# Later columns of w_ada as 24 pieces of 512 KB through a ring of seven, and x reloaded behind them

**Trace summary.** One profiled execution on the slowest core, in us unless ns is written; L12 is line 12 of the kernel. 1 busy time (PEld: TensorE's weight loads), 2 busy tenths in 40 slices (PEclk: granted clock), 3 DMA queues, 4 the chain that ended last, 5 costly groups with the idle time before them and its releaser, 6 DMA issues.

```text
span 947.2 us, 13596 instructions; the slowest of 8 cores (936.0 to 947.2 us)
## 1 busy us (share of the span) xinstructions
PE 881.6 (93%) x4565; PEld 412.3 (44%) x4565; DVE 442.1 (47%) x828; ACT 310.0 (33%) x467; POOL 48.8 (5%) x89
## 2 busy tenths in 40 slices
PE   1478989999899899999999999999999999999995
PEld 0133434444344344444444444444444444444484
DVE  2844745666775557664854523212333332112354
ACT  3443466556322322222653211111114111111143
POOL 0321010000000000000000000000000000001001
PEclk9989999999999999999999999999999999999998
DMA  8964456642457464445054554334555763435222
GB/s 270 288 184 134 91 120 114 126 118 46 110 174 192 159 183 99 113 88 125 12 111 101 123 112 102 58 62 70 97 98 125 150 139 68 75 62 98 56 89 90
DMA packets 43635, 109.78 MB, mean 116 GB/s; under 512 B 4784, under 2 KB 27568, under 8 KB 37808
## 3 DMA queue, kind: packets, MB, share of 16 engines
q0 software_dynamic: 7776, 48.34, 28.7%
q1 hardware_dynamic: 35248, 60.05, 20.6%
q10 hardware_dynamic: 544, 0.52, 0.2%
HBM read 140.33 MB, written 8.39 MB: 157 GB/s over the span
## 4 chain that ended last, share of the span: by engine, by line
PE 78%; DMA 11%; DVE 4%; issue 3%; ACT 2%; SPq 1%; DVEq 0%; POOL 0%; ACTq 0%; POOLq 0%
PE ps L473 76%; DMA arena<-wada 8%; PE ps L525 2%; DMA arena<-w 2%; DMA arena<-xc 1%; DVE arena L924 1%; DMA arena<-cb 1%; DVE ps L1042 1%; DVE arena L993 1%; DVE arena L997 0%; SPq L1335 0%; ACT L689 0%; ACT L654 0%; DVE arena L917 0%; SPq L1327 0%
## 5 line engine op out<-in xcount | busy, mean ns | idle before, releaser
L473 PE MATMUL ps<-arena 128*128 128x512 bf16 (+1 forms) x3989 | 834.8, 372 | 48.5 <-DVE arena L906 16.6
L473 PEld LDWEIGHTS ps<-arena 128*128 128x128 bf16 x3989 | 391.5, 98 | 491.0 <-issue 66.2
L1111 DVE TENSOR_TENSOR arena<-ps,arena 128x512 bf16<-128x512 f32 x88 | 60.9, 692 | 208.3 <-PE ps L473 178.1
L796 ACT ACTIVATE arena<-ps 128x512 f32<-128x512 f32 x88 | 52.2, 595 | 200.7 <-PE ps L473 200.6
L818 ACT ACTIVATE arena<-arena 128x512 f32<-128x512 f32 (+1 forms) x40 | 21.8, 544 | 123.2 <-DVE arena L1139 123.2
L1139 DVE SCALAR_TENSOR_TENSOR arena<-ps,arena 128x512 f32<-128x512 f32 (+1 forms) x40 | 25.7, 643 | 70.5 <-PE ps L473 70.1
L1042 DVE SCALAR_TENSOR_TENSOR ps<-arena 128x256 f32<-128x256 f32 x96 | 41.4, 432 | 27.4 <-DMA arena<-wada 20.8
L1248 POOL DMA_DIRECT2D arena<-w x33 | 17.5, 531 | 572.1 <-PE ps L473 502.8
L757 ACT ACTIVATE arena<-ps,arena 128x512 f32<-128x512 f32 x32 | 22.0, 687 | 64.4 <-PE ps L473 39.8
L762 ACT ACTIVATE arena<-ps,arena 128x512 f32<-128x512 f32 x32 | 22.0, 687 | 50.4 <-PE ps L473 47.5
L1083 DVE SCALAR_TENSOR_TENSOR arena<-ps,arena 128x512 f32<-128x512 f32 x32 | 24.0, 749 | 18.9 <-PE ps L473 18.8
(11 more groups left out here) (81 smaller groups left out, 407.3 us busy)
## 6 DMA issues: line engine op xcount, KB each, us to landing
arena<-w POOLq DMA_DIRECT2D x33, 1024.0 KB, 8.8
arena<-wada SPq DMA_DIRECT2D x96, 128.0 KB, 2.9
arena<-wd POOLq DMA_DIRECT2D x16, 704.0 KB, 6.6
arena<-arena SPq DMA_DIRECT2D x64, 130.0 KB, 3.0
arena<-xc SPq DMA_DIRECT2D x8, 1024.0 KB, 10.4
arena<-wada SPq DMA_DIRECT2D x16, 512.0 KB, 17.3
arena<-xc SPq DMA_DIRECT2D x4, 2048.0 KB, 11.1
outT<-arena SPq DMA_DIRECT2D x26, 256.0 KB, 3.0
```

Of the source, the lines that this page charges most:

```text
L473: mm = e.matmul(out, lhsT=lt, rhs=rh, start=(i == 0), stop=(i == n - 1))
L796: e.activation(out=sg[i], in_=psum("gg", j, r), func=AF.Silu).then_inc(*sig_of("silu_g", ("sg", j, r), ("freed", "gg", j, r)))
L1111: e.tensor_tensor(out=ff(j, r), in0=psum("gv", j, r), in1=sg[i], op=ALU.mult).then_inc(*sig_of("ff_out", ("ff", j, r), ("freed", "gv", j, r)))
```

**Starting point.**

| what | before |
|---|---|
| time, median of 3 runs | 951.19 us |
| profiled execution: time, span of the slowest core (core 7) | 949.0 us, 947.2 us |
| spans of the eight cores | 936.0 to 947.2 us |
| TensorE matmul busy | 881.6 us, 93% |
| VectorE, ScalarE busy | 442.1 us (47%), 310.0 us (33%) |
| chain that ended last: TensorE, DMA, VectorE | 78%, 11%, 4% |
| of it DMA of w_ada into SBUF | 8% |

**Computes.**

```python
c_act = jax.nn.silu(c)                              # (8, 1024)
mod = c_act @ w_ada + b_ada                         # 6 parts of 1024 columns
sh1, sc1, gt1, sh2, sc2, gt2 = split(mod, 6)
h = rmsnorm(x, g1) * (1 + sc1) + sh1
p = h @ w_in                                        # conv_in, sc_in, gate_in
u = silu(layernorm(dwconv31(glu(conv_in)))) ; y_a = u @ conf_w_out
v = g_b * dwconv3(g_c * v)                  ; y_b = v @ sc_w_out
x = x + gt1 * ((sigmoid(gate_a) * y_a + sigmoid(gate_b) * y_b) @ w_o)
h2 = rmsnorm(x, g2) * (1 + sc2) + sh2
x = x + gt2 * ((silu(h2 @ w_g) * (h2 @ w_u)) @ w_down)
out = rmsnorm(x, final_g)                           # x: 2048 positions x 1024 channels a core
```

**Patch.** The 96 quarters become 24 whole pieces, one for a column group. They go through seven buffers in the region of x, which is free once the last convolution has read the shifted copy; the silu(c) that they are multiplied with is loaded whole, once, into the same region, in place of two halves. One piece is multiplied in each step of the background, in place of up to three quarters, straight into its column of `mod`; the additions of the quarters go away, and the discarded product goes to SBUF in place of PSUM. Blocks 0 to 2 of x come behind the last piece and wait until `mod` is done; block 3, which does not overlap the ring, is put before the first gate unit.

```diff
+NBG, NRING = 24, 7
     def bg_dma():
-        c = bg["dma"]
-        if c >= len(bg_list) or c - bg["dot"] >= 3:
-            return
-        if c == 48:
-            s.append(("bg_c", 1))
...
+        if bg["dma"] < NBG:
+            s.append(("bg_dma", bg["dma"]))
+            bg["dma"] += 1
+    def bg_start():
+        s.append(("bg_c",))
+        for _ in range(NRING):
+            bg_dma()
     def bg_step():
-        n = min(3, bg["dma"] - bg["dot"])
...
-        for _ in range(n):
+        if bg["dot"] < NBG:
             s.append(("bg_dot", bg["dot"]))
             bg["dot"] += 1
-        for _ in range(3):
             bg_dma()
+            if bg["dot"] == NBG:
+                s.append(("bg_end",))
+                s.extend([("xr", r) for r in range(3)])
...
     conv(3)
-    bg_step()
+    bg_start()
     for r in range(NR):
         sc(3, r)
         if r > 0:
             bg_step()
     flush()
+    s.append(("xr", 3))
     s.append(("load", "w8", 6, "B"))
     for m in range(KD):
         for r in range(NR):
             s.append(("gate", m, r))
             bg_step()
-        if m < NR:
-            s.append(("xr", m))
         if m in (1, 3, 5):
             s.append(("load", "w8", 7 + m // 2, "AB"[(m // 2) % 2]))
-    for _ in range(8):
-        bg_step()
...
-        cactH = f32ap(O_H1, 512)
-        ringG = [f32ap(O_H1 + 2048, 256), f32ap(O_H2, 256), f32ap(O_H2 + 1024, 256)]
-        modq = f32ap(O_H2 + 2048, 96)
+        cactG, junkG, ringG = f32ap(0, 1024), f32ap(4096, 1024), ring32(8192, NRING, 1024)
...
             def bg_dot(c):
-                w.wait_ge(*at("mm_m2", 3))
-                e.scalar_tensor_tensor(out=bank[7][:, 0:256], in0=ringG[i], scalar=1.0, in1=cactH[:, q * 256:(q + 1) * 256],
-                                       op0=ALU.mult, op1=ALU.mult, accum_out=modq[:, idx:idx + 1]).then_inc(
-                    *sig_of("bg_dve", ("bg_dot", c)))
+                e.scalar_tensor_tensor(out=junkG, in0=ringG[i], scalar=1.0, in1=cactG, op0=ALU.mult, op1=ALU.mult,
+                                       accum_out=mod[:, 16 + c:17 + c]).then_inc(*sig_of("bg_dve", ("bg_dot", c)))
...
+            def bg_c():
+                for r in range(NR):
+                    w.wait_ge(*at("xsh", r))
+                e.dma_start(out=cactG, in_=cb_d).then_inc(*landed("d_bgc", ("bg_c",)))
             def bg_dma(c):
-                if c >= 3:
-                    w.wait_ge(*at("bg_dot", c - 3))
-                off = n * 1024 + h * 512 + q * 256
-                e.dma_start(out=ringG[c % 3], in_=wada_d[:, off:off + 256]).then_inc(*landed("d_bg%d" % (c % 3), ("bg", c)))
+                w.wait_ge(*at("mm_cv", 3, 3))
+                if c >= NRING:
+                    w.wait_ge(*at("bg_dot", c - NRING))
+                e.dma_start(out=ringG[c % NRING], in_=wada_d[:, (16 + c) * 1024:(17 + c) * 1024]).then_inc(
+                    *landed("d_bg%d" % (c % NRING), ("bg", c)))
             def x_again(r):
-                w.wait_ge(*at("xsh", 3))
-                w.wait_ge(*at("mm_cv", 3, 3))
                 w.wait_ge(*at("t1b", 3, 3))
                 w.wait_ge(*at("mm_m2", 3))
+                if r < 3:
+                    w.wait_ge(*at("mod2"))
                 e.dma_start(out=xs[:, r * 4096:(r + 1) * 4096], in_=xc_d[r]).then_inc(*landed("d_xr%d" % r, ("xr", r)))
```

More of the change, by code:

```diff
@@ L76, in _order @@
     pend = []
-    bg_list = [(h, n, q) for h in (0, 1) for n in range(16, 40) for q in (0, 1)]
-    bg = {"dma": 0, "dot": 0, "init": False, "fin": False, "step": 0, "half1": 0, "pending": False, "silu": 0}
+    bg = {"dma": 0, "dot": 0}
     def step():
@@ L106, in bg_dma @@
     def bg_dma():
-        c = bg["dma"]
-        if c >= len(bg_list) or c - bg["dot"] >= 3:
-            return
-        if c == 48:
-            s.append(("bg_c", 1))
-            bg["half1"], bg["pending"] = bg["step"], True
-        bg["dma"] += 1
-        s.append(("bg_dma", c))
-    def bg_step():
[L117 to L122, removed]
-            for _ in range(3):
[L124 to L128, removed]
-        n = min(3, bg["dma"] - bg["dot"])
-        if bg["dot"] >= 48 and (bg["pending"] or bg["step"] < bg["silu"] + 2):
-            n = 0
-        for _ in range(n):
+        if bg["dma"] < NBG:
[5 more added lines that the diff above has]
+            bg_dma()
+    def bg_step():
+        if bg["dot"] < NBG:
             s.append(("bg_dot", bg["dot"]))
             bg["dot"] += 1
-        for _ in range(3):
             bg_dma()
-        if bg["dot"] >= len(bg_list):
-            bg["fin"] = True
-            s.append(("bg_end",))
+            if bg["dot"] == NBG:
+                s.append(("bg_end",))
+                s.extend([("xr", r) for r in range(3)])
     s.append(("open",))
@@ L340 @@
         LOAD_AFTER[_k, _i] = [LAST_USE[_all[_all.index((_k, _i, _s)) - 1][:2]]]
-BG = [(h, n, q) for h in (0, 1) for n in range(16, 40) for q in (0, 1)]
 SC_SLOT = "EAB"
@@ L744, in sc_v, with bg_silu @@
                              scale=vcol(C_SCW + j * 3 + 2)).then_inc(*sig_of("sc_act", ("acc0", j, r)))
-            def bg_silu(h):
-                w.wait_ge(*at("bg_c", h))
-                e.activation(out=cactH, in_=cactH, func=AF.Silu).then_inc(*sig_of("bg_silu", ("cactH", h)))
+            def bg_silu():
+                w.wait_ge(*at("bg_c"))
+                e.activation(out=cactG, in_=cactG, func=AF.Silu).then_inc(*sig_of("bg_silu", ("cactG",)))
             def gate(m, r):
@@ L872, in _ @@
                     sc_v(*a)
-                elif kind == "bg_silu":
-                    bg_silu(*a)
+                elif kind == "bg_c":
+                    bg_silu()
                 elif kind == "gate":
@@ L1026, in sc_b @@
                     *sig_of("sc_dve", ("v", j, r), ("freed", "sc_b", j, r)))
-            def bg_zero():
-                e.memset(modq, 0.0).then_inc(*sig_of("bg_dve", ("modq0",)))
             def bg_dot(c):
-                h, n, q = BG[c]
-                i = c % 3
-                idx = (h * 24 + (n - 16)) * 2 + q
+                i = c % NRING
                 w.wait_ge(*at("bg", c))
-                w.wait_ge(*at("cactH", h))
+                w.wait_ge(*at("cactG"))
                 if c > 0:
                     w.wait_ge(*at("bg_dot", c - 1))
-                else:
-                    w.wait_ge(*at("modq0"))
-                w.wait_ge(*at("mm_m2", 3))
-                e.scalar_tensor_tensor(out=bank[7][:, 0:256], in0=ringG[i], scalar=1.0, in1=cactH[:, q * 256:(q + 1) * 256],
-                                       op0=ALU.mult, op1=ALU.mult, accum_out=modq[:, idx:idx + 1]).then_inc(
-                    *sig_of("bg_dve", ("bg_dot", c)))
-            def bg_end():
[L1047 to L1054, removed]
+                e.scalar_tensor_tensor(out=junkG, in0=ringG[i], scalar=1.0, in1=cactG, op0=ALU.mult, op1=ALU.mult,
+                                       accum_out=mod[:, 16 + c:17 + c]).then_inc(*sig_of("bg_dve", ("bg_dot", c)))
+            def bg_end():
+                w.wait_ge(*at("bg_dot", NBG - 1))
                 e.tensor_tensor(out=mod[:, 16:40], in0=mod[:, 16:40], in1=vecs[:, C_BADA + 16:C_BADA + 40], op=ALU.add).then_inc(
@@ L1207, in _ @@
                     sc_b(*a)
-                elif kind == "bg_zero":
-                    bg_zero()
                 elif kind == "bg_dot":
@@ L1425, in _ @@
                 elif kind == "bg_c":
-                    bg_c(*a)
+                    bg_c()
                 elif kind == "bg_dma":
```

**Estimate beforehand.** The prediction took TensorE to bound the kernel from conv(3) on, interrupted by w_ada work: 6.5 us of idle plus 1.5 to 2 of clock, less 0.5, is 8 us off 951.2; forecast 943.5 us, range 938.5 to 949.5.

**After the run.** Faster: a run takes 0.8% less time than it did.

| what | before | after |
|---|---|---|
| time | 951.19 us | 941.6 us (941.19 to 943.08) |
| profiled execution: time, span of the slowest core (core 7 in both) | 949.0 us, 947.2 us | 941.53 us, 939.7 us |
| spans of the eight cores | 936.0 to 947.2 us | 934.9 to 939.7 us |
| VectorE busy | 442.1 us | 429.1 us |
| chain: TensorE, DMA; of it DMA of w_ada | 78%, 11%; 8% | 83%, 6%; 3% |

The ratio of the times is 0.992, with a 95% interval of 0.9897 to 0.9943: a gain of 0.8%, about 7.5 us, clear of the measurement's uncertainty. The two profiled executions differ by 7.5 us as well; the 9.6 us between the two medians is more than the ratio bears out.

The account below looks back on a forecast made before the run.

Parts of the forecast that it names:

- The main cause: Gate stage, 245 to 330 us: dots before gate operations wait for pieces asked one step earlier; TensorE idles 6.5 us.
- The sum: Whole kernel: idle TensorE and clock won, less a late piece, take 8 us off 951.2 us, giving 943.5 us.
- 6.5 us of idle: TensorE between 245 and 330 us: idle time lost to the w_ada work, to be won back.
- 1.5 to 2 us of clock: Behind the idle, TensorE's granted clock read 0.95 for 30 us; 1.5 to 2 us to be won back.
- 0.5 us for a late piece: Background pieces of w_ada after the change: about 0.5 us taken off the gain for one landing late.
- The dots: VectorE background: 24 whole dots of 1.25 us take 30 us in place of 55, worth nothing by themselves.
- x: Behind the last piece: three blocks start about 352 us, need some 33 us, in time for w_o near 408.
- The second half of c: Gate stage, 290 to 330 us: named with the w_ada pieces among TensorE's interruptions, with no size of its own.
- The burst: At 220 us, 4 MB on eight cores delays gate weights due at 242; 10 us delay would give 955 us.

**Why the prediction was right, point by point.**

**The main cause.** The prediction said that TensorE idled in the gate stage because VectorE's dots stood in front of the gate operations and waited for pieces of w_ada asked for one step ahead (a step is one turn of the background, some 5.2 us), and that a ring of seven, filled from 220 us on, would end this. So it was. In the trace before, the dots had waited 20.8 us in 13 places for their pieces; after, in none, on any of the eight cores. TensorE's idle at 245 to 330 us fell from 6.53 to 0.77 us. That the lead is what counts is shown by the kernel after with one buffer in place of seven: everything else of the change was there and its pieces landed sooner (3.7 against 5.2 us by the median), yet its dots waited 54.9 us, and the time was 958.4 us in place of 941.6, above that of the kernel before (ratio 1.0055). How many buffers are enough is not shown: only one, six and seven were run.

**The sum.** It was 6.5 us of idle, plus 1.5 to 2 us of clock, less 0.5 us for a late piece: 8 us off 951.2, put at 943.5 us. Measured were 941.6 us, a ratio of 0.992. On the slowest core the stretch from the end of the last convolution to the last matmul shrank by 7.7 us (718.3 to 710.6). Idle at 245 to 330 us gave 5.8 of them. The clock gave about 1.3: behind its longest gap, the 3.0 us up to 330.07, TensorE worked the 2.6 us to 332.7 at a granted clock of 0.50, the lower of the clock's two levels, 1.2 and 2.4 GHz, and after the change the reading is 1.00 throughout. This is a little under the 1.5 to 2 that were forecast, since the clock had already fallen while TensorE still stood idle. Some 0.6 us stays open. Two other terms were a little off and cancel: no piece was late, and 0.77 us of the idle was never w_ada's. It stands in the trace before as well, as TensorE's wait for the last short-conv unit on VectorE (0.8 us). That the median came out 1.9 us under the forecast belongs to no term of the sum: the medians differ by 9.6 us, the profiled executions, from which the terms are read, by 7.5.

**The slowest core.** The prediction took the sum from one core and let it stand for the time. It holds because the cores that had idled most were the slow ones: before, cores 3, 4 and 7 idled 6.0, 6.3 and 6.5 us at 221 to 330 us and had spans of 946.8 to 947.2 us, cores 2 and 5 idled 1.6 and 2.1 us and had 936.7 and 936.0. After, every core idles 0.8 to 1.3 us, and the spans lie between 934.9 and 939.7 us. The fast cores won almost nothing. The stretch from the last convolution to the last matmul tells it best, on the six cores whose chain passes through both: before it took 711.6 and 712.1 us on cores 2 and 5, 716.1 on core 1 and 718.3 to 719.6 on cores 3, 4 and 7; after, 710.6 us on each of the six. What is left of the difference between these six arises ahead of the change.

**The dots.** Predicted were 30 us for the 24 whole dots in place of 55, worth nothing by themselves. A dot took 1.218 us and 0.083 for its sum, 31 us in all. With every dot done twice the ratio to the kernel before was still 0.9922, with an interval of 0.9897 to 0.9946, though VectorE was then busier than before the change (93.2 against 68.2 us at 221 to 330 us). "Nothing" was slightly too strong: in the 10 us at the end of the short-conv units, the doubling cost TensorE 1.7 us.

**x.** The three blocks behind the last piece were predicted to start at 352 us and to be in time for the output projection near 408; they started at 355.8 us, and TensorE waited for nothing there. Putting x later in the kernel before, and nothing else, gave a ratio of 0.9981, with 1 in its interval: most of the waits for w_ada went along with x, to 360 to 385 us. The change itself has one block between the pieces, asked for at 251.7 us, and putting two of the four there, with six buffers, kept the gain (0.9896). So the place of x is not the cause. With one step of lead the blocks of x held up the dots in both places; with six or seven they did not. All four blocks between the pieces were not tried, since the ring lies in their region.

**The second half of c.** The prediction put it among the interruptions without a price of its own. On the slowest core ScalarE's wait for it, in front of a gate sigmoid, ended the longest idle of TensorE, 3.0 of the 6.5 us, and the fall of the clock came with it; VectorE's dots ended 2.8 us. So on this core more was lost behind the half of c than behind a quarter, and the prediction did not say so. The half, too, was asked for one step ahead. With it fetched early, block 3 of x moved behind the background for this and nothing else changed, the kernel before took 950.04 us, a ratio of 1.0001: the wait for ScalarE was gone, and the dots, still one step ahead, came to a quarter that took 9.1 us to land at 331 us. What one wait gives up, the next takes.

**The burst.** The strongest way to the other side was that 4 MB asked for at 220 us would delay the gate weights. It did not come about: TensorE waited for no weights between 221 and 420 us on any core, on core 7 with the DMA engines 0.57 busy at 220 to 245 us and 0.89 at 245 to 255.

**The size of the transfers**, which the prediction left out, does not matter here: with each piece fetched in four transfers of 128 KB the kernel took 940.92 us, a ratio of 0.9911. The Trainium skill, "Perfetto Trace Analysis", section "DMA Optimizations", says that transfers below 2 KB carry a large cost each and that merging them helps a kernel bound by DMA. The quarters have 1 KB in a partition; this stage is bound by TensorE and was late for want of lead, and there no run shows a gain from merging.

**What to carry to other kernels.**

Where background work stands in the same in-order program as work that TensorE waits for, count how many steps ahead its data are asked for, and compare that lead with the longest landing in the stage (here quarters that took 8 to 11 us behind weights or x) and not with the median (2.9 us for a quarter, within a step of 5.2 us). Buffers that are dead for a while, here x's own region, can pay for the lead. Removing the transfers in the way one by one (x later, c earlier) won nothing that could be told, since the wait came back at the next one; and what is won must be sought on the slowest cores.

**What was not expected of the hardware.**

- Idle spread over a stage cost more than its length: with one buffer TensorE idled 10.3 us more than after the change between 221 and 420 us, and behind its two longest gaps (2.3 and 3.0 us) the clock read 0.72 at 270 to 276 us and 0.66 at 348 to 358 us where it had read 1.00, up to 5 us more (0.28 of 6 and 0.34 of 10 us).
- Eight cores with one program lost 0.9 to 5.8 us each to the same waits (idle at 221 to 330 us over the 0.8 us that is left after the change), though each has the same list of transfers. They lost it in pairs: of the neighbours 0 and 1, 2 and 3, 4 and 5, 6 and 7 one was slow each time (1, 3, 4 and 7), and its loads of 1 MB of weights at 221 to 420 us took 10.6 to 11.1 us by the median, those of the other 8.3 to 8.6 us. In 34 of the 39 executions of the kernel before beside the experiments the four slower cores were again one of each pair, now the one and now the other. What the two share is not shown.
